# Feed-forwards of a streaming encoder layer: a third weight set for the third last down block, first down splits on three engines, T3 and biases in other places

**Profile.** The page is one execution under the profiler, slowest core; times in us unless marked ns, Lnnn a source line. Parts: engine busy times, 40 slices in busy tenths (PEclk is TensorE's granted clock), DMA queues, the critical chain, the costliest instruction groups (busy, mean ns, idle before and its releaser), DMA issues. The chain is left out here.

```text
span 3319.9 us, 58632 instructions
## 1 busy us (share of the span) xinstructions
PE 3165.6 (95%) x21619; PEld 3007.1 (91%) x21619; DVE 1622.5 (49%) x3287; ACT 1140.8 (34%) x1936; POOL 1107.0 (33%) x631
## 2 busy tenths in 40 slices
PE   6999999999889999999999998889998999999997
PEld 5999999999879999998877797888998999999997
DVE  5744444466475243551222215776428544445663
ACT  3322323211134233233433415885123333332113
POOL 2433333344431111111111024775143434434433
PEclk8999999999999999999999999999999999999999
DMA  8143444532221221317767754664412212215321
GB/s 282 64 146 130 152 149 146 178 108 81 67 85 61 91 100 51 109 69 240 261 226 263 247 168 124 142 142 142 163 49 90 69 65 78 79 67 179 104 84 58
DMA packets 275136, 423.88 MB, mean 128 GB/s; under 512 B 33462, under 2 KB 198894, under 8 KB 274740
## 3 DMA queue, kind: packets, MB, share of 16 engines
q1 hardware_dynamic: 248276, 388.22, 36.0%
q10 hardware_dynamic: 26720, 33.70, 2.8%
HBM read 334.18 MB, written 83.50 MB: 126 GB/s over the span
## 5 line engine op out<-in xcount | busy, mean ns | idle before, releaser
L354 PE MATMUL psum<-acts_hi,w_hi 128*128 128x384 f32 (+1 forms) x3552 | 1191.5, 335 | 35.4 <-POOL w_lo L1610 22.4
L358 PE MATMUL psum<-acts_hi,w_lo 128*128 128x384 f32 (+1 forms) x3552 | 1156.7, 326 | 0.0
L357 PE MATMUL psum<-acts_lo,w_hi 128*128 128x384 f32 (+1 forms) x3552 | 1156.3, 326 | 0.0
L354 PEld LDWEIGHTS psum<-acts_hi,w_hi 128*128 128x128 f32 x3552 | 671.2, 189 | 65.8 <-issue 47.5
L357 PEld LDWEIGHTS psum<-acts_lo,w_hi 128*128 128x128 f32 x3552 | 671.6, 189 | 4.0 <-issue 0.3
L358 PEld LDWEIGHTS psum<-acts_hi,w_lo 128*128 128x128 f32 x3552 | 670.4, 189 | 0.0
L344 POOL TENSOR_TENSOR w_lo<-w_raw,w_hi 128x2048 fp32r<-128x2048 f32 x44 | 205.0, 4658 | 836.2 <-ACT w_hi L338 836.2
L1995 DVE SCALAR_TENSOR_TENSOR x<-psum,mods,x 128x384 f32<-128x384 f32 (+1 forms) x504 | 287.3, 570 | 224.7 <-PE psum L358 224.7
L1030 POOL TENSOR_TENSOR w_lo<-w_sum,w_hi 128x512 fp32r<-128x512 f32 x160 | 212.3, 1347 | 474.3 <-DVE w_sum L1013 449.6
L1030 POOL TENSOR_TENSOR w_lo<-w_raw,w_hi 128x512 fp32r<-128x512 f32 x120 | 158.1, 1321 | 137.3 <-ACT w_hi L1020 137.1
L1023 ACT ACTIVATE w_hi<-w_sum 128x512 fp32r<-128x512 f32 x160 | 101.3, 634 | 283.8 <-DVE w_sum L1013 282.8
(11 more groups left out here) (337 smaller groups left out, 5682.9 us busy)
## 6 DMA issues: line engine op xcount, KB each, us to landing
w_raw<-in_ffn_w SPq DMA_DIRECT2D x66, 1024.0 KB, 5.3
kc<-in_cache_k SPq DMA_DIRECT2D x32, 1024.0 KB, 6.5
vc<-in_cache_v SPq DMA_DIRECT2D x16, 2048.0 KB, 7.6
ada_raw<-in_w_ada SPq DMA_DIRECT2D x28, 1024.0 KB, 5.0
w_raw<-in_w_in SPq DMA_DIRECT2D x28, 1024.0 KB, 5.5
u_t<-gu SPq DMA_DIRECT2D x44, 576.0 KB, 2.8
sq<-u_t SPq DMA_DIRECT2D x20, 1152.0 KB, 5.1
x_spill<-x SPq DMA_DIRECT2D x6, 1536.0 KB, 10.1
```

The source lines that it names most:

```text
L354: pass1 = eng.matmul(out, whi, ahi, start=first, stop=False)
L357: eng.matmul(out, whi, alo, start=False, stop=False)
L358: return eng.matmul(out, wlo, ahi, start=False, stop=last)
```

**Starting point.**

- time, median of 3 runs: 3322.35 us (3321.76 to 3325.67)
- the profiled execution: 3321.68 us, span 3319.9 us
- PE busy: 3165.6 us (95%)
- PEld busy: 3007.1 us (91%)
- DVE busy: 1622.5 us (49%)
- ACT busy: 1140.8 us (34%)
- POOL busy: 1107.0 us (33%)
- mean granted TensorE clock: 0.984
- HBM: 126 GB/s over the span

**Reference program.**

```python
D_MODEL = 1024
D_FF = ((8 * D_MODEL // 3 + 255) // 256) * 256    # 2816

def swiglu(h, w1, w3, w2):
    return (jax.nn.silu(h @ w1) * (h @ w3)) @ w2

def ffn_sublayer(x, mod, base, g, w1, w3, w2):
    h = modulate(rms_norm(x, g), mod[:, base], mod[:, base + 1])
    gate = 1 + mod[:, base + 2][:, None, :]
    return x + MACARON_W * gate * swiglu(h, w1, w3, w2)
...
    xp = ffn_sublayer(xp, mp, 0, ffn1_norm[l], ffn1_w1[l], ffn1_w3[l], ffn1_w2[l])
    xs = ffn_sublayer(xs, ms, 0, ffn1_norm[l], ffn1_w1[l], ffn1_w3[l], ffn1_w2[l])
...
    xp = ffn_sublayer(xp, mp, 6, ffn2_norm[l], ffn2_w1[l], ffn2_w3[l], ffn2_w2[l])
    xs = ffn_sublayer(xs, ms, 6, ffn2_norm[l], ffn2_w1[l], ffn2_w3[l], ffn2_w2[l])
```

**Modification.**

- Down block 8 (`THIRD`) is split into weight set 2 and into `acts_hi[:, 2:4]`, `acts_lo[:, 2:4]`; blocks 9 and 10 take the sets that blocks 6 and 7 leave, so block 9 waits for block 6 and block 10 for block 7 (`back = 3`). The loop over blocks is shorter by one pair.
- Block 0: ScalarE copies the weights first, and its waits change: the weights' after the up product with S2 (M6), u's as before. GpSimd subtracts the weights; the two subtractions of u move to VectorE, between c22 and c12 of the last up block.
- Up half, first pair: T3's high part before the last plain gate (was after it), its low part on GpSimd before S2's.
- The bias of the modulation unit is added ahead of `sum_w` and `c22` (was behind them).

The diff, cut to its core:

```diff
--- before.py
+++ after.py
@@ -1224,7 +1224,7 @@
             if n == 4:
                 right_split_hi(eng, f, 0, T2)
                 right_split_hi(eng, f, 0, T4)
-        right_split_hi(eng, f, 0, T3)
+                right_split_hi(eng, f, 0, T3)
...
@@ -1263,10 +1263,10 @@
...
-        for j in (A11, A12, S1, S2):
+        for j in (A11, A12, S1):
             left_lo(eng, f, 0, 0, j)
         right_split_lo(eng, f, 0, T3)
-        for j in (S3, S4, A22):
+        for j in (S2, S3, S4, A22):
             left_lo(eng, f, 0, 0, j)
         right_split_lo(eng, f, 1, T3)
         right_split_lo(eng, f, 1, T4)
@@ -1354,12 +1354,14 @@
             for s in range(2):
                 sum_v(p, w, s)
             ahead(S2)
+            if row is not None:
+                unit_bias(row, n)
             for s in range(2):
                 sum_w(p, w, s)
             for s in range(2):
                 c22(p, w, s)
-            if row is not None:
-                unit_bias(row, n)
+            if following is None:
+                down_first_u_lo(eng, f)
             ahead(S3)
             for s in range(2):
                 c12(p, w, s)
@@ -1534,13 +1536,19 @@
 
         return sq[:, LOW, run_of(t, 0)]
 
...
+    THIRD = FF_PAIRS - 3
+
+    def place(i, even):
+
+        return 2 if i is THIRD else int(even != (i is THIRD + 1 or i is THIRD + 2))
+
+    def down_home(i, at_):
         if i is FIRST_P:
             return u_q[:], u_u[:]
-        return (u_hi[:], u_lo[:]) if even else (acts_hi[:, 6:8, :], acts_lo[:, 6:8, :])
+        return ((acts_hi[:, 6:8, :], acts_lo[:, 6:8, :]), (u_hi[:], u_lo[:]),
+                (acts_hi[:, 2:4, :], acts_lo[:, 2:4, :]))[at_]
 
...
@@ -1568,62 +1576,85 @@
         for m in range(2):
             eng.wait_ge(sem(f"u_stored{m}"), AT(f, f"u_stored{m}") + 16 * FF_PAIRS)
         following_u(SECOND)
-        with eng.Fori(0, (FF_PAIRS - 3) // 2) as n:
+        with eng.Fori(0, LOOPED) as n:
             following(n * 2 + 2, 0)
             following_u(n * 2 + 2)
             following(n * 2 + 3, 1)
             following_u(n * 2 + 3)
-        following(FF_PAIRS - 1, 0)
-        following_u(FF_PAIRS - 1)
+        for i in range(THIRD, FF_PAIRS):
+            following(i, i % 2)
+            following_u(i)
 
     SECOND = 1
-    LOOPED = (FF_PAIRS - 3) // 2
+    LOOPED = (FF_PAIRS - 5) // 2
+
+    def down_raw_w(eng, f, n, raw):
+        eng.wait_ge(sem(f"w_raw_loaded{raw}"), n * 16 + 16 * ((FFN1_RAWS, FFN2_RAWS)[f][raw] + 1 + SEVENS + 1))
+        return w_raw[raw][:]
+
+    def down_first_hi(eng, f):
+        wait_used(eng, f, LAST, 1, S2)
+        eng.activation(w_hi[1][:], down_raw_w(eng, f, 0, 0), ACT.Copy).then_inc(sem("down_w_hi"), 1)
+        wait_product(eng, f, LAST, 1, M7, 1)
+        eng.wait_ge(sem("u_loaded"), AT(f, "u_loaded") + 32)
+        for t in range(2):
+            eng.activation(runs(u_q[:, t, :]), first_raw(t), ACT.Copy).then_inc(sem("down_u_hi"), 1)
+
+    def down_first_w_lo(eng, f):
+        eng.wait_ge(sem("down_w_hi"), AT(f, "down_w_hi") + 1)
+        eng.tensor_tensor(w_lo[1][:], w_raw[0][:], w_hi[1][:].bitcast(F32), ALU.subtract).then_inc(sem("down_w_lo"), 1)
+
+    def down_first_u_lo(eng, f):
+        for t in range(2):
+            eng.wait_ge(sem("down_u_hi"), AT(f, "down_u_hi") + t + 1)
+            eng.tensor_tensor(runs(u_u[:, t, :]), first_raw(t), runs(u_q[:, t, :]).bitcast(F32),
+                              ALU.subtract).then_inc(sem("down_u_lo"), 1)
 
     def down_split_hi(eng, f, i, n, even):
 
-        raw, st = (0, 1) if even else (1, 0)
-        if i is FIRST_P:
-            wait_product(eng, f, LAST, 1, M7, 1)
-        elif i is SECOND:
+        raw, at_ = 0 if even else 1, place(i, even)
+        if i is SECOND:
             eng.wait_ge(sem("a_full"), AT(f, "a_full") + UP_END)
         else:
-            eng.wait_ge(sem("b_full"), i * 24 + (AT(f, "b_full") - 24))
+            back = 3 if i is THIRD + 1 or i is THIRD + 2 else 2
+            eng.wait_ge(sem("b_full"), i * 24 + (AT(f, "b_full") + 24 - 24 * back))
             if even:
                 for m in range(2):
                     eng.wait_ge(sem(f"u_stored{m}"), AT(f, f"u_stored{m}") + 16 * FF_PAIRS)
         eng.wait_ge(sem("u_loaded"), i * 16 + (AT(f, "u_loaded") + 32))
-        hi, _ = down_home(i, even)
+        hi, _ = down_home(i, at_)
         for t in range(2):
-            into = runs(hi[:, t, :]) if i is FIRST_P else hi[:, t, :]
-            eng.activation(into, down_raw(i, t), ACT.Copy).then_inc(sem("down_u_hi"), 1)
-        eng.wait_ge(sem(f"w_raw_loaded{raw}"), n * 16 + 16 * ((FFN1_RAWS, FFN2_RAWS)[f][raw] + 1 + SEVENS + 1))
-        eng.activation(w_hi[st][:], w_raw[raw][:], ACT.Copy).then_inc(sem("down_w_hi"), 1)
+            eng.activation(hi[:, t, :], sq[:, t, :], ACT.Copy).then_inc(sem("down_u_hi"), 1)
+        eng.activation(w_hi[at_][:], down_raw_w(eng, f, n, raw), ACT.Copy).then_inc(sem("down_w_hi"), 1)
 
     def down_split_lo(eng, f, i, even):
-        raw, st = (0, 1) if even else (1, 0)
-        hi, lo = down_home(i, even)
+        raw, at_ = 0 if even else 1, place(i, even)
+        hi, lo = down_home(i, at_)
         for t in range(2):
             eng.wait_ge(sem("down_u_hi"), i * 2 + (AT(f, "down_u_hi") + t + 1))
-            into, high = [runs(h[:, t, :]) if i is FIRST_P else h[:, t, :] for h in (lo, hi)]
-            eng.tensor_tensor(into, down_raw(i, t), high.bitcast(F32), ALU.subtract).then_inc(sem("down_u_lo"), 1)
+            eng.tensor_tensor(lo[:, t, :], sq[:, t, :], hi[:, t, :].bitcast(F32), ALU.subtract).then_inc(
+                sem("down_u_lo"), 1)
         eng.wait_ge(sem("down_w_hi"), i + (AT(f, "down_w_hi") + 1))
-        eng.tensor_tensor(w_lo[st][:], w_raw[raw][:], w_hi[st][:].bitcast(F32), ALU.subtract).then_inc(sem("down_w_lo"), 1)
+        eng.tensor_tensor(w_lo[at_][:], w_raw[raw][:], w_hi[at_][:].bitcast(F32), ALU.subtract).then_inc(
+            sem("down_w_lo"), 1)
 
     def down_splits_hi(eng, f):
-        down_split_hi(eng, f, 0, 0, True)
-        down_split_hi(eng, f, 1, 0, False)
+        down_first_hi(eng, f)
+        down_split_hi(eng, f, SECOND, 0, False)
         with eng.Fori(0, LOOPED) as n:
             down_split_hi(eng, f, n * 2 + 2, n + 1, True)
             down_split_hi(eng, f, n * 2 + 3, n + 1, False)
-        down_split_hi(eng, f, FF_PAIRS - 1, (FF_PAIRS - 1) // 2, True)
+        for i in range(THIRD, FF_PAIRS):
+            down_split_hi(eng, f, i, i // 2, i % 2 == 0)
 
     def down_splits_lo(eng, f):
-        down_split_lo(eng, f, 0, True)
-        down_split_lo(eng, f, 1, False)
+        down_first_w_lo(eng, f)
+        down_split_lo(eng, f, SECOND, False)
         with eng.Fori(0, LOOPED) as n:
             down_split_lo(eng, f, n * 2 + 2, True)
             down_split_lo(eng, f, n * 2 + 3, False)
-        down_split_lo(eng, f, FF_PAIRS - 1, True)
+        for i in range(THIRD, FF_PAIRS):
+            down_split_lo(eng, f, i, i % 2 == 0)
 
...
@@ -1633,8 +1664,8 @@
 
     def down_group(eng, bank, d, tokens, blocks):
 
-        for n, (even, (hi, lo)) in enumerate(blocks):
-            whi, wlo = down_weights(1 if even else 0)
+        for n, (at_, (hi, lo)) in enumerate(blocks):
+            whi, wlo = down_weights(at_)
             for t in range(2):
                 last = mm3(eng, ps[bank][:, 0:CH], whi[:, t, 128 * d:128 * d + 128], wlo[:, t, 128 * d:128 * d + 128],
                            hi[:, t, tokens], lo[:, t, tokens], n == 0 and t == 0, n == len(blocks) - 1 and t == 1)
@@ -1653,12 +1684,14 @@
                     if i is FIRST_P and c == 0 and 1 <= d <= 3:
                         eng.wait_ge(sem("up_moved"), AT(f, "up_moved") + 6 + 20 * SEVENS - 3 + d)
                     eng.wait_ge(sem("y_free"), i * 24 + (AT(f, "y_free") + c * 8 + d - 4 + 1))
-                    down_group(eng, down_bank(c, d), d, tokens_of(c), [(even, down_home(i, even))])
+                    down_group(eng, down_bank(c, d), d, tokens_of(c), [(place(i, even), down_home(i, place(i, even)))])
 
         body(0, True)
         with eng.Fori(0, LOOPED) as n:
             body(n * 2 + 1, False)
             body(n * 2 + 2, True)
+        body(THIRD - 1, False)
+        body(THIRD, True)
         down_ready(eng, f, FF_PAIRS - 2)
         down_ready(eng, f, FF_PAIRS - 1)
         if f == 0:
@@ -1672,7 +1705,7 @@
 
     def last_down(eng, f, s, d, c):
         eng.wait_ge(sem("y_free"), AT(f, "y_free") + DOWNS - 24 + s * 8 + d - 3 + 1)
-        down_group(eng, last_bank(s, d), d, tokens_of(c), [(False, down_home(1, False)), (True, down_home(2, True))])
+        down_group(eng, last_bank(s, d), d, tokens_of(c), [(at_, down_home(SECOND, at_)) for at_ in (1, 0)])
 
     def down_add(eng, f, i, c, d):
         eng.wait_ge(sem("b_full"), i * 24 + (AT(f, "b_full") + c * 8 + d + 1))
@@ -1708,7 +1741,7 @@
             if d >= 6:
                 hi_tile(eng, 1, 0, 2 * (d - 6))
                 hi_tile(eng, 1, 0, 2 * (d - 6) + 1)
```

(12 more changed lines are left out.)

**Effect.** New time over old: 0.9928, so faster.

| | before | after |
|---|---|---|
| time, median | 3324.01 us (4 runs, 3321.76 to 3327.29) | 3299.38 us (4 runs, 3295.77 to 3302.65) |
| ratio, 95% interval | | 0.9928 (0.9916 to 0.9939) |
| profiled span | 3319.9 us | 3293.9 us |

A forecast was written before the change was run, and what follows sets the result against it. The prediction took TensorE to bound the feed-forwards, idling only where low halves of a split come late. Its terms, 28 + 8 + 4 + 3 = 43 us, took 3322 to 3279 us, range 3269 to 3291.

The forecast's parts named there:

- Merged pair: Feed-forward down blocks 9 and 10: a third weight set removes 22.4 us of weight waits and the slow clock after; 28 us.
- The fear in the prediction: Splits of blocks 8 and 9 come late, 11 us waits only move earlier: about 3330 us; slower by over 0.2%: 0.02.
- Biases: Modulation unit's bias, moved about 2.9 us earlier on VectorE: nine waits totalling 7.8 us go; counted as 8 us.
- T3: Up half, first pair: 8.4 us of weight-sum waits shrink, but the second half waits for T1's low half; 4 us.
- First down: First down block: 9.6 us of waits go, but a wait of about 4 us at the second returns most; 3 us.
- The three small parts: Biases, T3 and first down, the terms besides the merged pair: 8 + 4 + 3 us.

**Why the prediction was wrong.**

The direction was right; the size was not, 24.6 us in place of 43. The main cause of the shortfall is a loop of TensorE code, stages behind the change, that had to be loaded again because the change moved it: 10.5 us. Step by step:

- **Missed altogether, and the main cause of the shortfall: where the change puts TensorE's code.** The sum had no term for it: I costed the engines' work and not the program's layout. Two down blocks taken out of a loop move the projection's loop, stages later, by 578 instructions, and it is then loaded again in each further pass: at the start of the second and third pass TensorE stops for 3.09 and 2.68 us, with waits of 1.45 and 1.09 us just ahead, and the granted clock is down behind (0.75 and 0.72 over 6 us). With only this code move, the kernel before went from 3324.25 to 3334.32 us; with the loop moved on by two more blocks of straight code, the changed kernel went from 3299.38 to 3288.92. So 10 to 11 of the 18 us that were missing are this.

  The instruction queue's packets are 16 KB each (1.62 MB in 99), 256 instructions of 64 bytes. Cut into such pieces from the start of TensorE's compiled program, the loop touches 7 of them in the kernel before and in the changed kernel with more straight code, where nothing is loaded between its passes, and 8 in the changed kernel and in the kernel before with its code moved, where it is loaded again. That 7 fit and 8 do not is an inference from these positions, not tested by itself. The attention's loop agrees with it: it is longer (1761 TensorE instructions in its second pass), touches 8 pieces in all these kernels, and stops TensorE for 5 to 6 us at the start of its second pass in all of them. So the sign stood in the trace of the kernel before, with instruction packets at 1701, 1705 and 1708 us while TensorE stood still:

```profile
PE psum L2511 <- issue: 6.0, 1, 6.0
```

  The Trainium skill, "Runtime: NRT & Kernel Launch", section "Instruction fetch mechanics", gives TensorE 128 KiB (2048 instructions), refilled in blocks of 16 KiB (256), and says that a taken branch to a target outside the current window of two pages stalls for a fetch. The trace agrees on the blocks and on the stall. It differs on the window: 1625 instructions ran three times without a load (no packet from 1218 to 1518 us), which is more than six blocks, and the measurement decides.

- **Merged pair: 28 us forecast; the waits went as forecast, and a new cost of 4.5 us came in.** The wait of 11.2 us and the slow stretch behind it are gone in both feed-forwards: there the lead of the changed kernel over the kernel before grows by 13.4 and 14.1 us, 27.5 together. One cost was not foreseen. Block 9's low parts now fall into block 7's last chunk, where the add has a step with both inputs in SBUF. VectorE's timeline and GpSimd's, kernel after:

```profile
3194.16 4.05 DVE L2033 TENSOR_TENSOR x<-x,s_tmp 128x128 f32<-128x128 f32 x1
...
3193.45 4.62 POOL L1638 TENSOR_TENSOR w_lo<-w_raw,w_hi 128x2048 fp32r<-128x2048 f32 x1
```

  That small add takes 0.28 us where GpSimd is idle; here it ends 0.14 us after GpSimd's subtraction. TensorE finds no free PSUM bank, as VectorE has not emptied one, and waits 1.64 us:

```profile
3198.27 0.44 PE L354 MATMUL psum<-acts_hi,w_hi 128*128 128x384 f32 x1 [1.64 <-DVE x L2033]
```

  Blocks 3 to 8 take 160.3 and 160.4 us with the third set, and 158.1 in each kernel without it: 2.1 to 2.3 us per feed-forward. So the third set by itself gives about 23 us. The fear in the prediction that the 11 us waits only move to an earlier block came true in small, with this wait of 1.64 us. Between two kernels that differ in it and run the projection's loop alike the medians are 27.1 us apart, close to the forecast in part by luck: 4.9 us more, from a small sum that no step of the prediction reckoned with (the last point below), stand in the trace of the one and not of the other. That the medians hold them too is likely, not shown. The Trainium skill, "SBUF — State Buffer", section "Who interferes with whom", calls the port pair that VectorE and GpSimd share an exclusive lock, and says that a VectorE instruction with two SBUF inputs contends with a GpSimd instruction that reads SBUF. The trace agrees, with 4.05 us for an add of 0.28 beside a subtraction of 4.62.

- **Biases: 8 us forecast.** Biases and T3 together give 9.7 us in the first feed-forward, nearly all of it the biases, since T3 gave next to nothing. This step held; each of the nine waits cost a little more than the 0.9 us that it lasted.

- **T3: 4 us forecast for both feed-forwards, about 0.1 us each measured** (32.4 us from the last plain gate to an early copy of the following block before, 32.3 after). Another 0.9 us of lead comes right behind in the second feed-forward, but it comes as well in the kernel before with only its code moved, so it is not T3's. I named VectorE as the limit of the second half only. It is the limit of the whole stretch, busy 21.27 of 22 us in the kernel before and 21.95 in the kernel after:

```profile
2554.00:2576.00 22.00, 17.73 (x114) 17.25 (x114) 21.27 (x19) 10.54 (x17) 16.07 (x7) 0.84 0.22 75
```

```profile
2540.00:2562.00 22.00, 17.48 (x122) 16.14 (x121) 21.95 (x19) 9.15 (x16) 14.22 (x7) 1.00 0.23 75
```

  And T3's low half, brought forward on GpSimd, now runs beside VectorE's sums of whole activations: the same two took 5.02 us before. From the first feed-forward of the kernel after:

```profile
119.37 7.49 DVE L1048 TENSOR_TENSOR x<-acts_hi,acts_lo 128x2304 f32<-128x2304 f32 x2
...
120.87 3.56 POOL L1073 TENSOR_TENSOR b_u<-t,b_q 128x1152 fp32r<-128x1152 f32 x1 [7.04 <-ACT b_q L1067]
```

  One wait of 4.2 us became six of at most 1.7 us, 4.5 us together; that the granted clock was 1.00 here, and 0.84 in the same stretch before, was worth nothing, since TensorE was not the limit.

- **First down: 3 us forecast, nothing gained by the traces.** I forecast that most would be given back at the second block, with a wait of about 4 us; it was 3.23 us, with the clock at 0.50 behind it, and 1.34 us ahead of it for VectorE's adds. In the first feed-forward the lead grew by 4.0 us at the first add and stood at 1.2 us less than at the start by block 3. With the first splits alone put back, the stretch to block 3 took 72.6 and 72.9 us in place of 73.0 and 72.8. (The median with them put back was 2.7 us higher, 3302.06 against 3299.38, in runs that spread over 13 us.) The mechanism was right, the part that is given back was mis-sized, all in place of most: the second block's weights come late either way.

```profile
3017.77 4.57 POOL L1638 TENSOR_TENSOR w_lo<-w_raw,w_hi 128x2048 fp32r<-128x2048 f32 x1
...
3022.54 0.69 PE L354 MATMUL psum<-acts_hi,w_hi 128*128 128x384 f32 x1 [3.23 <-DVE x L2033]
```

```profile
3022.00:3027.00 5.00, 4.46 (x14) 4.46 (x15) 5.00 (x10) 3.74 (x3) 2.84 (x2) 0.50 0.72 260
```

  The wait is put down to an add there, but TensorE starts 0.2 us after GpSimd's subtraction ends (3017.77 + 4.57 = 3022.34).

The three small parts together, measured with the third set left out, are worth 8.2 us where 15 were forecast. So of the 18.4 us that were missing, 10.5 are the loop that is loaded again, 6.8 the small parts and 0.9 the third set with its 4.9 us of luck. That these add up is no further proof, as they are differences between the medians of the same four kernels.

- **One piece stays open: the 4.9 us.** At the end of the first feed-forward a small sum of GpSimd's, which TensorE waits for, takes 1.44 us in the traces of the changed kernel and of the one with more straight code, and 5.11 or 5.12 us in the four others (the kernel before, the same with its code moved, the third set left out, the first splits put back). TensorE's wait for it is 4.55 us in the kernel before and 0.24 us after. GpSimd's timeline, before and then after:

```profile
949.56 5.11 POOL L810 TENSOR_TENSOR sq<-sq 128x384 f32<-128x384 f32 x1 [0.42 <-ACT sq L802]
```

```profile
931.11 1.44 POOL L810 TENSOR_TENSOR sq<-sq 128x384 f32<-128x384 f32 x1 [0.41 <-ACT sq L802]
```

  In both traces VectorE begins a row of low parts just ahead (at 949.49 and 931.05 us), so the order alone does not tell the two cases apart. The third set does not bring the gain by itself: the kernel with the first splits put back has it, and shows 5.12 us. Why the one or the other time is met was not tested.

**What to carry to other kernels.**

Taking rounds out of a loop moves all code behind it: where a later loop is nearly as long as what TensorE holds, count its instructions in the compiled program, and look at the instruction queue's packets in its second pass before the gain of the edit is judged, and try the loop at another position. Before an engine's work is brought forward, look at what the other of VectorE and GpSimd does at the new time: a small operation with two SBUF inputs can wait out a subtraction of 4.6 us. And a wait that ends on one engine is worth its length only if no other engine is busy all through the stretch: T3's was 4.2 us long and gave 0.1.

**What the runs showed of the hardware that was not expected.**

A longer program can be the faster one: 578 more TensorE instructions of straight code, at the right place, took 10.5 us off, and the same number cost the kernel before 10.1 us. In the loop that is loaded again only the start of a pass stops TensorE (about 3 us, twice); further loads through the pass cost nothing that the trace shows. Behind stops of 1.45 and 3.09 us, and of 1.09 and 2.68 us, the granted clock was 0.75 and 0.72 over 6 us.
